# A router joined to the list of the product before it, and scatters awaited one stage later

### What is the reference?

```python
x = layer_norm(ALPHA * x + merged @ w_out, ln1_g, ln1_b)
p_group = softmax(x @ wg + bg)                       # 512 x 4
pg_top, g_sel = top_k(p_group, 1)
logits_e = (x @ we + be).reshape(m, 4, 8)[arange(m), g_sel[:, 0]]
pe_top, e_sel = top_k(softmax(logits_e), 2)
gate = pg_top * pe_top / sum(pe_top)
expert = g_sel * 8 + e_sel                           # 512 x 2
...
h = silu(x[buf_tok] @ w_gate[e]) * (x[buf_tok] @ w_up[e])   # by expert
y = h @ w_down[e]
```

### What does the change do?

`router` no longer opens a block. It returns its groups, its loads and its GpSimd program, and `mixer_out` appends the groups to its own list; the logits wait for the transposes of the normed rows (`needs=turned`) instead of for the end of a block. The router's loads are issued behind those of the norm, and its constants are written at the start of the block `wout_p`. So that both sets of buffers have room at once, the router's buffers lie in memory of earlier steps (`M.ada`, `M.causal`). GpSimd no longer waits at the end for its scatters; `gathers`, in the block of the experts, waits for them before it loads `slot_token`. The arithmetic of the router is the same.

```diff
-def mixer_out(M, merged):
+def mixer_out(M, merged, route):
 ...
         gs += stores[2:] + rest1
-        products(M, "wout_p", gs, tiles=3, extra={"sync": load})
+        with Stage(nc, "route") as sr:
+            routed, load_router, tokens = router(M, sr, route, t0 + 3, top1 + rest1)
+
+            def loads(sp):
+                load(sp)
+                load_router(sp)
+            products(M, "wout_p", gs + routed, tiles=5, extra={"sync": loads, "gpsimd": tokens})
 ...
-def router(M, route):
+def router(M, st, route, t0, turned):
 ...
-        strict = st.sb("strict", [P, P])
+    strict = M.causal
 ...
-            pool.dma_start(M.slot_token..., zero[:, :]).then_inc(sig["slots"], 16)
-            pool.wait_ge(sig["slots"], 16)
-            pool.wait_ge(sig["dest"], 1)
+        pool.dma_start(M.slot_token..., zero[:, :]).then_inc(C.sig["slots"], 16)
+        pool.wait_ge(C.sig["slots"], 16)
+        pool.wait_ge(sig["dest"], 1)
             for t in range(TT):
                 for c in range(2):
                     pool.indirect_dma_start(
                         out=M.slot_token, ..., in_=token[:, t:t + 1], ...
-                        ).then_inc(sig["slots"], 16)
-            pool.wait_ge(sig["slots"], 16 * 9)
+                        ).then_inc(C.sig["slots"], 16)
 ...
-        chosen = group(logits, choose, "v")
+    chosen = group(logits, choose, "v", needs=turned)
 ...
-        products(M, "route_p", [chosen, weighed, cq[0][0], ranked, gated, cq[0][1], *cq[1]], tiles=2,
-                 extra={"sync": load, "gpsimd": tokens})
+    return [chosen, weighed, cq[0][0], ranked, gated, cq[0][1], *cq[1]], load, tokens
 ...
         def gathers(pool):
+            pool.wait_ge(M.context.sig["slots"], 16 * (1 + 2 * TT))
             pool.dma_start(idx[:, :], M.slot_token...).then_inc(sig["idx"], 16)
 ...
-                    mixer_out(M, merged)
-                router(M, route)
+                    mixer_out(M, merged, route)
                 experts(M, route)
```

More of the change, by code:

```diff
@@ L1973, in __init__ @@
         self.gain = st.sb("c_gain", [P, DK, 2])
-def mixer_out(M, merged):
+        self.token = st.sb("token", [P, TT], I32)
+        self.sig = st.sig
+def mixer_out(M, merged, route):
     nc, A, C = M.nc, M.A, M.context
@@ L2051, in mixer_out @@
         gs += stores[2:] + rest1
-        products(M, "wout_p", gs, tiles=3, extra={"sync": load})
-def router(M, route):
[L2058 to L2065, removed]
-        strict = st.sb("strict", [P, P])
[L2067 to L2128, removed]
-                           ).then_inc(sig["slots"], 16)
-            pool.wait_ge(sig["slots"], 16)
-            pool.wait_ge(sig["dest"], 1)
[L2132 to L2136, removed]
-            pool.wait_ge(sig["slots"], 16 * 9)
[L2139 to L2176, removed]
-        def places(dve, bank, link):
-            link(dve.tensor_copy(cnt[:, 0, :], bank[:, 128:160]))
-            link(dve.tensor_scalar(cnt[:, 1, :], cnt[:, 0, :], float(HALF), None, ALU.is_gt))
-            for n in range(1, -(-(T - HALF) // P)):
-                link(dve.scalar_tensor_tensor(cnt[:, 1, :], cnt[:, 0, :], float(HALF + n * P), cnt[:, 1, :],
-                                              ALU.is_gt, ALU.add))
-            link(dve.memset(cnt[:, 3, :], 1.0))
-            link(dve.tensor_tensor_scan(cnt[:, 2, :], cnt[:, 3, :], cnt[:, 1, :], 0.0, ALU.mult, ALU.add))
-            link(dve.tensor_tensor(cnt[:, 3, :], cnt[:, 2, :], cnt[:, 1, :], ALU.subtract))
-            link(dve.scalar_tensor_tensor(cnt[:, 3, :], cnt[:, 3, :], float(NE // 2 - HALF * NBLK), place[:, :],
-                                          ALU.add, ALU.subtract))
-            rank = bank[:, 0:128].rearrange("p (t n) -> p t n", n=32)
-            link(dve.scalar_tensor_tensor(tmp[:, :, :], rank, float(NBLK), rows(place[:, :], 32),
-                                          ALU.mult, ALU.add))
-            link(dve.scalar_tensor_tensor(em[:, :, :], rank, float(HALF), rows(cnt[:, 3, :], 32),
@@ new lines, in mixer_out, with bc, rows, load @@
+        with Stage(nc, "route") as sr:
[5 more added lines that the diff above has]
+def router(M, st, route, t0, turned):
+    A, C, sig = M.A, M.context, st.sig
+    spare = M.ada.rows[:, :, :].rearrange("p s n -> p (s n)")
+    folded = M.ada.cs[:, :, :].rearrange("p k n -> p (k n)")
+    biases = M.ada.b[:, :, :].rearrange("p l n -> p (l n)")
+    w = st.sb("w", [P, DK, 36])
+    wb = st.sb("wb", [P, 36])
+    lg = st.sb("lg", [P, TT, 36])
+    iota, place = biases[:, 0:32], biases[:, 32:64]
+    token = C.token
+    strict = M.causal
+    nums = st.sb("nums", [1, SPARE])
+    zero = st.sb("zero", [P, NBLK], I32)
+    wrap, tmp = (folded[:, x * P:(x + 1) * P].rearrange("p (t n) -> p t n", t=TT) for x in range(2))
+    ge = st.sb("ge", [P, TT, 4])
+    gh = st.sb("gh", [P, TT, 4])
+    em = spare[:, 0:P].rearrange("p (t n) -> p t n", t=TT)
+    hot = spare[:, P:4 * P].rearrange("p (c t n) -> p c t n", c=3, t=TT)
+    s = biases[:, 64:96].rearrange("p (c t) -> p c t", t=TT)
+    cnt = st.sb("cnt", [P, 4, 32])
+    le = spare[0:1, 4 * P:8 * P].rearrange("p (c n) -> p c n", n=32)
+    lef = st.sb("lef", [1, SPARE])
+    dest_f = st.sb("dest_f", [P, 2, TT])
+    def bc(x, n):
+        return x.unsqueeze(2).to_broadcast([P, TT, n])
+    def rows(x, n):
+        return x.unsqueeze(1).to_broadcast([P, TT, n])
+    def load(sp):
+        sp.dma_start(w[:, :, 0:4], A["r_group"][0].rearrange("(k p) n -> p k n", p=P)
+                     ).then_inc(sig["w"], 16)
+        sp.dma_start(w[:, :, 4:36], A["r_expert"][0].rearrange("(k p) n -> p k n", p=P)
+                     ).then_inc(sig["w"], 16)
+        sp.dma_start(wb[:, 0:4], row_bcast(A["r_group_b"][0], 4)).then_inc(sig["b"], 16)
+        sp.dma_start(wb[:, 4:36], row_bcast(A["r_expert_b"][0], 32)).then_inc(sig["b"], 16)
+    def logits(pe, bank):
+        pe.wait_ge(sig["w"], 32)
+        for t in range(TT):
+            last = matmuls(pe, bank[:, t * 36:(t + 1) * 36],
+                           [(M.xT[:, k, t * P:(t + 1) * P], w[:, k, :]) for k in range(DK)])
+        return last
+    def ranks(pe, bank):
+        pe.wait_ge(sig["iotas"], 1)
+        for t in range(TT):
+            matmuls(pe, bank[:, t * 32:(t + 1) * 32],
+                    [(M.ones[:, :], hot[:, 2, x, :]) for x in range(t)]
+                    + [(strict[:, :], hot[:, 2, t, :])])
+        return matmuls(pe, bank[:, 128:160], [(M.ones[:, :], hot[:, 2, x, :]) for x in range(TT)])
+    def tokens(pool):
+        link = Chain(pool, sig["made"])
+        link(pool.iota(iota[:, :], pattern=[[1, 32]], base=-1000, channel_multiplier=0,
+                       allow_small_or_imprecise_dtypes=True))
+        link(pool.iota(place[:, :].rearrange("p (n x) -> p n x", x=2), pattern=[[1, NE // 2], [NBLK * HALF, 2]],
+                       base=0, channel_multiplier=0, allow_small_or_imprecise_dtypes=True))
+        link(pool.memset(wrap[:, :, :], 1.0 - P * NBLK))
+        link(pool.iota(nums[:, :], pattern=[[1, SPARE]], base=0, channel_multiplier=0,
+                       allow_small_or_imprecise_dtypes=True))
+        link(pool.iota(token[:, :], pattern=[[P, TT]], base=0, channel_multiplier=1))
+        link(pool.memset(zero[:, :], 0))
+        link(pool.memset(strict[:, :], 1.0))
+        link(pool.affine_select(out=strict[:, :], in_=strict[:, :], compare_op=ALU.is_gt, fill=0.0,
+                                base=0, pattern=[[1, P]], channel_multiplier=-1))
+        pool.sem_inc(sig["iotas"], 1)
+        pool.dma_start(M.slot_token.rearrange("(p n) o -> p (n o)", p=P), zero[:, :]
+                       ).then_inc(C.sig["slots"], 16)
+        pool.wait_ge(C.sig["slots"], 16)
+        pool.wait_ge(sig["dest"], 1)
+        for t in range(TT):
+            for c in range(2):
+                pool.indirect_dma_start(
+                    out=M.slot_token, out_offset=bass.IndirectOffsetOnAxis(route.dest[:, c, t:t + 1], 0),
+                    in_=token[:, t:t + 1], in_offset=None).then_inc(C.sig["slots"], 16)
+    def choose(dve, bank, link):
+        def one_hot(src, n, top, out, tmp_, least):
+            link(dve.tensor_reduce(top, src, AX, ALU.max))
+            link(dve.tensor_tensor(tmp_, src, bc(top, n), ALU.is_equal))
+            link(dve.tensor_tensor(tmp_, tmp_, rows(iota[:, 0:n], n), ALU.mult))
+            link(dve.tensor_reduce(least, tmp_, AX, ALU.min))
+            link(dve.tensor_tensor(out, rows(iota[:, 0:n], n), bc(least, n), ALU.is_equal))
+        dve.wait_ge(sig["b"], 32)
+        dve.wait_ge(sig["iotas"], 1)
+        link(dve.tensor_tensor(lg[:, :, :], bank[:, 0:TT * 36].rearrange("p (t n) -> p t n", n=36),
+                               rows(wb[:, :], 36), ALU.add))
+        one_hot(lg[:, :, 0:4], 4, s[:, 0, :], gh[:, :, :], ge[:, :, :], s[:, 1, :])
+        link(dve.tensor_tensor(ge[:, :, :], lg[:, :, 0:4], bc(s[:, 0, :], 4), ALU.subtract))
```

(78 more changed lines are left out.)

### What does the profiler show before the change?

One profiled execution on the slowest core, in us unless ns is written; L12 is line 12 of the kernel. 1 busy time (PEld: TensorE's weight loads), 2 busy tenths in 40 slices (PEclk: granted clock), 3 DMA queues, 4 the chain that ended last, 5 costly groups with the idle time before them and its releaser, 6 DMA issues. The chain is left out here.

```text
span 4183.3 us, 38449 instructions
## 1 busy us (share of the span) xinstructions
PE 3772.9 (90%) x14796; PEld 2136.3 (51%) x14796; DVE 1747.9 (42%) x3047; ACT 759.7 (18%) x1696; POOL 170.5 (4%) x377
## 2 busy tenths in 40 slices
PE   7988777799878989999777999999998899999999
PEld 3653664444534435455433545458744555447844
DVE  0118743444523211111144555355446556345546
ACT  0212211111112201000122434010001354111000
POOL 1001000000010000000020200000000300000000
PEclk9989777799889999999988999999999999999999
DMA  7543001223266588888753110132222201122221
GB/s 294 180 160 112 1 4 51 91 101 122 93 245 271 205 331 352 343 340 343 309 190 107 41 61 21 71 111 81 81 81 86 103 21 61 61 81 81 81 81 60
DMA packets 197672, 575.73 MB, mean 138 GB/s; under 512 B 24548, under 2 KB 34580, under 8 KB 184232
## 3 DMA queue, kind: packets, MB, share of 16 engines
q1 hardware_dynamic: 177608, 517.31, 33.0%
q10 hardware_dynamic: 12000, 29.46, 2.0%
q0 software_dynamic: 7888, 26.53, 1.8%
HBM read 541.54 MB, written 31.73 MB: 137 GB/s over the span
## 5 line engine op out<-in xcount | busy, mean ns | idle before, releaser
L342 PE MATMUL ps<-out_sums 128*128 128x256 f32 (+1 forms) x1152 | 333.6, 450 | 2.3 <-issue 2.3
L342 PEld LDWEIGHTS ps<-out_sums 128*128 128x128 f32 x1152 | 218.7, 190 | 114.2 <-issue 94.5
L342 PE MATMUL ps<-mixers_xT,ring 128*128 128x512 f32 (+1 forms) x480 | 209.2, 594 | 0.9 <-PEq L272 0.9
L342 PE MATMUL ps<-ring,layers_hT 128*128 128x512 f32 x416 | 186.7, 607 | 21.8 <-PEq L126 11.3
L2262 PE MATMUL ps<-ring,mixers_xT 128*64 128x512 f32 x416 | 184.0, 599 | 3.8 <-issue 2.8
L2263 PE MATMUL ps<-ring,mixers_xT 128*64 128x512 f32 x416 | 186.5, 605 | 0.0
L342 PE MATMUL ps<-ring,out_hidden 128*128 128x512 f32 x384 | 167.4, 592 | 0.0
L342 PEld LDWEIGHTS ps<-mixers_xT,ring 128*128 128x128 f32 (+1 forms) x480 | 88.6, 187 | 115.8 <-issue 115.6
L342 PE MATMUL ps<-ring,deep_c_hT 128*128 128x512 f32 (+2 forms) x352 | 132.6, 534 | 11.8 <-PEq L272 11.0
L342 PEld LDWEIGHTS ps<-ring,layers_hT 128*128 128x128 f32 x416 | 79.6, 194 | 123.1 <-issue 119.1
L342 PE MATMUL ps<-out_hidden 128*128 128x512 f32 x288 | 125.7, 593 | 6.2 <-issue 6.2
(11 more groups left out here) (894 smaller groups left out, 6490.0 us busy)
## 6 DMA issues: line engine op xcount, KB each, us to landing
ring<-in_w_ff SPq DMA_DIRECT2D x44, 2048.0 KB
ring<-in_w_in SPq DMA_DIRECT2D x40, 2048.0 KB
ring<-in_e_up SPq DMA_DIRECT2D x27, 2048.0 KB
ring<-in_e_gate SPq DMA_DIRECT2D x25, 2048.0 KB
ring<-in_e_down SPq DMA_DIRECT2D x25, 2048.0 KB
ring<-in_w_ada SPq DMA_DIRECT2D x24, 2048.0 KB
ring<-in_w_out SPq DMA_DIRECT2D x8, 2048.0 KB
deep_ring_more<-in_e_gate SPq DMA_DIRECT2D x8, 2048.0 KB, 7.8
```

The source lines that it names most:

```text
L342: last = pe.matmul(out, lhsT, rhs, start=(j == 0), stop=(j == len(pairs) - 1))
```

### How long did it take before?

| what | us |
|---|---|
| time, median of 3 runs (range) | 4184.86 (4181.7 to 4187.54) |
| the profiled execution's own time | 4185.21 |
| its span | 4183.3 |
| TensorE matmuls busy (PE) | 3772.9, 90% of the span |
| TensorE weight loads busy (PEld) | 2136.3, 51% |
| VectorE busy (DVE) | 1747.9, 42% |
| ScalarE busy (ACT) | 759.7, 18% |
| GpSimd busy (POOL) | 170.5, 4% |
| mean granted clock of TensorE | 0.945 |

### Did it help?

The kernel needs nearly the same time, 0.19% less.

| | before | after |
|---|---|---|
| time, median of 11 runs, us | 4184.86 | 4178.26 |
| lowest to highest, us | 4179.47 to 4191.12 | 4171.38 to 4182.93 |
| the profiled execution's own time, us | 4185.21 | 4171.38 |
| its span, us | 4183.3 | 4169.4 |
| mean granted clock in it | 0.945 | 0.948 |

The ratio of after to before is 0.9981, with a 95% interval of 0.9972 to 0.9990. By the ratio that is 8.0 us gained (0.19% of 4185 us), by the interval 4.2 to 11.7 us; the two medians lie 6.6 us apart. On the page of before, the three slices from 1046 to 1360 us read 878 for PE, 889 for PEclk and 266 for DMA.

The account below looks back on a forecast made before the run. The prediction took TensorE to bound the kernel, idle at both block ends: 8.7 us and about 6 us make 14.7, less 1 us for the gather, so 4184.9 - 14 = 4171 us, range 4162 to 4179 us.

Parts of the forecast that it names:

- The first gap, ahead of the logits: Between the last transposed rows (1109.8 us) and the logits (1118.6): logits can begin at about 1110, 8.7 us off the path.
- The second gap, ahead of the experts' block: TensorE's 11.05 us wait until 1170.2: with GpSimd's wait moved, the context's products start about 6 us sooner after the scatters.
- 1.5 us that the prediction allowed for a barrier: At the block end before the context's products: 1.5 us allowed for the barrier after the last scatter is issued.
- The gather of the first experts' rows has slack: First gather issued at 1175.7, context's products ended near 1187: some slack, but its chain gains less, so 1 us off.
- The clock is counted as nothing: Clock at 0.50 through the logits and 0.60 after the second gap: expected to stay, nothing counted.
- The gain is carried through the experts' stage: Experts' stage waits little for weights (5.7 us on one tile); fetches move up with TensorE, nearly all gain reaches the end.

### Why was the prediction right in its direction and too large in size?

By the ratio over all runs the kernel became faster by 8.0 us (0.9981, interval 0.9972 to 0.9990); the medians went from 4184.86 to 4178.26 us. The cause is the joint list. TensorE stood idle at two block ends before: between the last transposed rows and the router's logits, and between the router's last product and the context's products that open the experts' block. The change closed the first of these gaps and left the second. The logits no longer wait for the end of a block, and so neither for the landing of the stores nor for the fetch of the router's weights: 8.75 us between the last transposed rows and the logits became 0.10 us. With the joint list and the old wait for the scatters put back, the kernel took 4178.5 us (ratio 0.9986, 0.9977 to 0.9994). With only that wait moved, and the router still in a block of its own, the ratio was 0.9997 (0.9989 to 1.0006).

Point by point:

- **The first gap, ahead of the logits: 8.7 us off the path.** Right: 8.65 us (8.75 less 0.10). The router's weights had landed long before, as the prediction said (the larger load was issued at 1036.9 us and took 13.6 us); the stores had not (the last was issued at 1105.3 us and took 9.8 us), but nothing waits for them there any more.
- **The second gap, ahead of the experts' block: with the wait for the scatters moved, the block has to see only the last scatter issued, so the next products start 6 us sooner.** This step failed. The idle time went from 11.05 to 10.87 us. The end of the block holds until GpSimd's DMAs have landed, with or without a wait in the program: 7.3 us lay between the end of the last issue (1153.07) and the start of the next block (1160.37) with the wait moved, and 7.5 us before (1162.69 to 1170.16). With the wait moved, the last scatter landed at 1159.7 us, 0.7 us ahead of that start. When the block ended by a barrier of semaphores that GpSimd's DMAs have no part in, the gap was 0.89 us, and without any scatters it was 0.81 us. (The 1.5 us that the prediction allowed for a barrier stood on no row; these two ends put it under 1 us.) The prediction took the wait in the source for the one that holds the block; the profile named only the start of a block as what ended the idle time, and that left open what the block had waited for.
- **The gather of the first experts' rows has slack; 1 us is taken off for it.** Too small, and it would have undone the second step even if that had come true. The chain is fixed: last scatter issued, landing, load of the indices, gather. With the barrier of semaphores TensorE began the context's products 10 us sooner and then stood 9.13 us for the first gather; the kernel took 4180.2 us, no less than the changed kernel. The gap at the block's end had only hidden that wait. The gathers themselves also landed later there, in 9.2 us instead of 5.4 us, and the products behind the wait ran at half the clock (0.51).
- **The clock is counted as nothing.** Right for this change: the logits run at 0.50 before and after, and the products behind the second gap begin at half speed in both. Where that gap was under 1 us, those products took 13.97 us at a clock of 1.00, instead of 16.39 us behind the gap of 10.87 us. The Trainium skill says in "TensorE: Matmul & The Clock Gate", Part 1, that an idle TensorE falls back to 1.2 GHz and that activity releases it to 2.4 GHz; the rows at the second gap agree. The logits of the changed kernel do not show the second half of it: they ran at 0.50 for all of their 13.7 us, with TensorE counted as busy throughout.
- **The gain is carried through the experts' stage.** Right: the first expert's product came 10.1 us sooner and that of the fourth pair 10.4 us; the waits for weights did not grow. The prediction counted those on one tile (5.7 us in three before, 4.9 us in two after); over all tiles of that stage they were 15.8 us and 16.0 us.

The sum was 14.7 us, less 1 us. Without the 6 us of the second step and the deduction it is 8.7 us, or 4176 us, and the measured interval of 4.2 to 11.7 us holds that. The range of 4162 to 4179 us held the time near its upper end, while the chance of 0.80 for a gain of over 0.2% leaned on the step that failed: the measured 0.19% lies at that border.

Only a part of the gap could have been won by the end of the block. The scatters themselves are on the path: the changed kernel without them (all slots then hold one token, so its result is not the router's) took 4165.9 us, 12 us less. Its profiled execution, the fastest of its four at 4161.9 us, owes about 2 us to a higher clock in the logits.

### What carries over to other kernels?

A join of two stages pays by what the end of the first one waits for, and that is read at the last useful instruction of each engine: here stores that nothing in the next stage needed, and small loads that could have been issued 80 us sooner. A wait that is taken out of the program is not taken out of the kernel if the end of the block, or a reader behind it, waits for the same transfer; so before it is counted, follow the chain from that transfer to its first reader and see what the reader would then stand for. And one profile a side shows where the time went, but the size is taken from the runs: a dip of the clock in one of the two executions was worth 5.5 us here, two thirds of what the change is worth.

### What did the runs show of the hardware?

- A block that ended in the ordinary way held TensorE, SyncE and GpSimd until GpSimd's outstanding DMAs had landed: the next block began 0.7 us behind the last landing (1159.7 to 1160.4 us). With none of them outstanding, TensorE was idle 0.81 us across it, with a weight fetch of SyncE still in flight.
- A scatter of 128 token numbers took about 1.27 us to issue (0.97 us and 0.30 us to the next) and 6.2 us (median) from issue to landing; the load of 16 KB of indices took 5.0 us. The Trainium skill gives in "DMA: Bandwidth & Descriptors", section "Anatomy of one DMA — SWDGE (gpsimd) path", about 2.0 us of fixed cost for a DMA that GpSimd issues, most of it the confirmation of the write. The two measured here are about two and a half and three times that, beside other transfers (236 GB/s in all from 1143 to 1153 us), and the measurement decides.
- The first gathers landed in 5.4 us (median of three) in the changed kernel, with the DMA engines moving 179 GB/s meanwhile, and in 9.2 us where the experts' block had begun sooner, beside 335 GB/s. That the other transfers are the reason was not tried.
